# Seven fetches of down-projection weights moved from the gated stage to the attention stage of a one-layer hybrid decoder step, with thirteen converted-weight slots and the first two gate weights interleaved

## Chip, cores, metric

One Trainium2 chip, 8 cores, each with its own inputs and outputs and no exchange between them. The time of a run is that of the slowest core, in microseconds (us). All data is 32-bit floating point.

## What is computed

One layer on 1024 prompt tokens and 8 sample tokens, model width 1024, gated width 2816:

```
h = RMSNorm(x);  [q | f | i | g | u] = h @ w_in
A (4 heads): f = lb + (1-lb)*sigmoid(f);  S_t = diag(f_t) S_{t-1} + (1-f_t) outer i_t
             o = RMSNorm_head(S_t^T silu(q_t)) * sigmoid(g)
B (4 groups): trailing mean over 2/4/8/16 tokens minus the token, per-group map, scale
x = x + concat(A, B) @ w_out
x = x + CrossAttn(RMSNorm(x), memory K/V)         # 4 heads, 256 memory tokens
x = x + (silu(a) * b) @ w_ffn_out,   [a | b] = RMSNorm(x) @ w_ffn_in
y = RMSNorm(x)
```

Outputs are y for prompt and samples, the new recurrent states, the last 15 pooling inputs, and the memory keys and values.

## The kernel before, in words

**Split over cores.** Each core owns 128 prompt tokens and one sample token (129 columns, `NC`). To have its own recurrent state without an exchange, each also computes gates f and values i for up to 896 earlier tokens (`PRE`). The program is the same on all cores.

**Weights.** Every weight is cut into units of 128 x 1024 elements, 512 KB: f, q, i, g, u (4 each), mk (8), out (8), cq (8), mv (8), co (8), ffn (44: a stripe of a and one of b for each f of 22), down (22). TensorE consumes them in that order. They are fetched by SyncE into a ring of ten slots `raw` (`load_upto`, line 322): the load of a unit waits on the counter `used` until the unit ten places ahead of it in the ring has been consumed. SyncE's instructions are one queue, so a fetch or store written between two calls of `load_upto` stands between those loads.

**Exact products.** A product that needs more precision than one pass of TensorE gives is made of three: high*high, high*low, low*high. ScalarE copies a raw weight to its rounded high part (`w_hi`), VectorE subtracts to get the low part (written over the raw slot, except for the f units). Units of f, i, mk and mv are treated so (`SPLIT`), and the first 17 down units (`TU`). The other units are used as they are, eight matmuls each (line 1134).

**Head.** The gate products of heads 0 and 1 run first, block by block of x (`xp`, eight blocks k of 448 KB, block 0 in two halves): `forget` (line 1139). The weight units 0 and 1 come in pieces: two blocks of each by ScalarE's own queue (line 502), the next two of each from SyncE (line 340), the rest as ring loads (line 331). ScalarE rounds each piece (508, 525, 486) and each block of x (521), VectorE makes the low parts (754, 763, 733, 758), and TensorE's product for block k waits for both. After eight blocks come the products on `xog` (line 1155).

**Attention stage.** cq, memory values mv (with softmax and the sample token's attention between), then co. The memory keys and values are stored (lines 380 and 383) as their tiles are complete. The region that begins at c0 held tiles of the recurrence and of pooling, which have all been read by the time out has been computed.

**Gated stage.** 22 passes f of two units each (line 1134), one bank of eight each. VectorE scales the pair (`ab`, 1066), ScalarE applies silu (690), VectorE multiplies to `s` (1026); `s_hi` (686) and `s_lo` (1031) are the parts of s. TensorE's pass f waits only for `ab` of pass f - 8.

**Down stage.** The first 768 outputs are computed token by row: 17 units in three products (lines 1455 to 1457), 22 row blocks k. Four row blocks take three units. The other 256 outputs take the last units, unsplit (line 1489). A split down unit j is prepared in two or three steps: VectorE first accumulates the sample token's share from the raw weight (`sample_part`, 1046), ScalarE makes the high part (`down_hi`, 682), VectorE the low part (`down_part`, 1058). `DOWN_AT` says in which passes f the first eight are prepared; the others follow behind the last pass. For j from `LATE` = 12 the sample share comes after all low parts. Units j < 6 (`EXTRA`) don't go through the ring: they have tiles of their own, `extra`, fetched between the ring loads of the gated stage (line 388), the first one behind the load of ffn+12. The high parts have 12 slots (`THIGH`), `t_hi` first and then `w_hi`. After line 1487 the sample share is added in, and the final norm follows.

## Time and profile before

| | us |
|---|---|
| median of 3 runs (367.08 to 389.3) | 367.98 |
| the profiled execution | 366.93 |
| its span on the slowest core, core 0 | 365.2 |
| its spans on the other cores | 361.2 to 364.9 |
| busy: TensorE matmul / weight load | 353.4 / 331.3 |
| busy: VectorE / ScalarE / GpSimd | 191.4 / 125.6 / 32.0 |
| moved by the DMA engines | 82.59 MB, mean 226 GB/s |

The span runs from the first to the last instruction of a core. Busy times are unions of an engine's instructions; the ends of matmuls are modelled, so a small wait of TensorE can be hidden in them, and it is safer to read the starts. Each matmul on 32-bit data is recorded as two. A bracket at the end of a timeline row gives the idle time ahead of it and what ended it.

### The profile page before, as it was taken

The page shows a single profiled execution, that of the slowest core. Times are in us where ns is not written, and L with a number is a line of the kernel's source. Part 1 is how long each engine was busy: PE and PEld are TensorE (multiplying, and loading weights), DVE is VectorE, ACT ScalarE, POOL GpSimd, SP SyncE. Part 2 cuts the span into 40 slices and gives each one's busy share as a digit, 9 for nine tenths or more (in the row PEclk, how much of TensorE's full clock was granted, in tenths as well). Part 3 has the DMA queues.
Part 4 walks back from the last instruction along what each step waited for, and adds up shares of the span by engine and source line. Part 5 has one row for each costly group of instructions (what it writes and reads, how often), then busy time and mean ns, then how long its engine had stood idle before and what let it go on. Part 6 is the DMA issues. An engine that isn't in the chain of part 4 may idle for free.

```text
span 365.2 us, 6070 instructions; the slowest of 8 cores (361.2 to 365.2 us)
## 1 busy us (share of the span) xinstructions
PE 353.4 (97%) x2536; PEld 331.3 (91%) x2536; DVE 191.4 (52%) x311; ACT 125.6 (34%) x215; POOL 32.0 (9%) x49
## 2 busy tenths in 40 slices
PE   7799999999999999999999999999999999999894
PEld 7699899888879999999998889999999998998694
DVE  2561189975003589630455663142218429389983
ACT  3646794073112396010042342003114113249012
POOL 1010031080000018000300000120000000000000
PEclk9999999999999999999999999999999999999998
DMA  7999983600008897869999763999999999997801
GB/s 142 328 314 321 315 270 117 176 0 2 0 0 215 206 316 118 256 196 246 313 333 331 209 184 108 298 273 291 327 345 333 319 312 328 336 336 231 243 2 59
DMA packets 24534, 82.59 MB, mean 226 GB/s; under 512 B 4265, under 2 KB 5033, under 8 KB 23483
## 3 DMA queue, kind: packets, MB, share of 16 engines
q1 hardware_dynamic: 24075, 81.68, 74.1%
q10 hardware_dynamic: 432, 0.52, 0.4%
q8 instruction: 20, 0.33, 0.4%
q14 instruction: 7, 0.06, 0.1%
HBM read 78.98 MB, written 3.21 MB: 225 GB/s over the span
## 4 chain that ended last, share of the span: by engine, by line
PE 79%; DMA 11%; DVE 4%; issue 2%; ACT 2%; SPq 1%; DVEq 0%
PE pm L1134 31%; PE pm L1145 9%; DMA raw<-in_weights 9%; PE pm L1237 4%; PE pm L1236 4%; PE pm L1235 4%; DMA xp<-in_x_before 3%; DVE sacc L1046 2%; PE pm L1294 2%; PE pm L1295 2%; PE pm L1296 2%; PE pm L1374 2%; PE pm L1489 2%; PE pm L1375 2%; PE pm L1376 2%; PE pm L1155 2%
## 5 line engine op out<-in xcount | busy, mean ns | idle before, releaser
L1134 PE MATMUL pm<-xg,raw 128*128 128x129 f32 x832 | 94.5, 275 | 0.8 <-DMA raw<-in_weights 0.8
L1134 PEld LDWEIGHTS pm<-xg,raw 128*128 128x128 f32 x832 | 93.5, 191 | 1.5 <-DMA raw<-in_weights 0.7
L486 ACT ACTIVATE w_hi<-raw 128x1024 fp32r<-128x1024 f32 (+1 forms) x24 | 23.8, 1017 | 48.1 <-DMA raw<-in_weights 34.3
L1145 PE MATMUL pm<-xp_hi,w_hi 128*128 128x448 f32 x128 | 30.9, 371 | 2.4 <-ACT xp_hi L521 2.2
L733 DVE TENSOR_TENSOR w_lo<-raw,w_hi 128x1024 fp32r<-128x1024 f32 x20 | 25.3, 1278 | 8.7 <-ACT w_hi L486 8.3
L1145 PEld LDWEIGHTS pm<-xp_hi,w_hi 128*128 128x128 f32 x128 | 23.5, 188 | 5.2 <-ACT xp_hi L521 1.8
L1066 DVE TENSOR_TENSOR ab<-pm,rb 128x258 f32<-128x258 f32 x22 | 9.2, 423 | 32.8 <-PE pm L1134 27.6
L1134 PE MATMUL pm<-xog,raw 128*128 128x129 f32 (+1 forms) x192 | 23.2, 278 | 0.0
L690 ACT ACTIVATE ab<-ab 128x129 f32<-128x129 f32 x22 | 6.8, 312 | 47.2 <-DVE ab L1066 47.2
L1134 PEld LDWEIGHTS pm<-xog,raw 128*128 128x128 f32 x192 | 22.7, 191 | 0.0
L1235 PE MATMUL pm<-w_hi,xp_hi 128*128 128x512 f32 x56 | 21.9, 391 | 0.0
L1237 PE MATMUL pm<-w_lo,xp_hi 128*128 128x512 f32 x56 | 21.8, 390 | 0.0
L1236 PE MATMUL pm<-w_hi,xp_lo 128*128 128x512 f32 x56 | 21.8, 389 | 0.0
L1046 DVE SCALAR_TENSOR_TENSOR sacc<-raw,s,sacc 128x512 f32<-128x512 f32 (+1 forms) x28 | 17.3, 616 | 3.1 <-DMA raw<-in_weights 0.9
L1294 PE MATMUL pm<-mem_hi,w_hi 128*128 128x256 f32 x64 | 18.7, 293 | 0.0
L1296 PE MATMUL pm<-mem_hi,w_lo 128*128 128x256 f32 x64 | 18.1, 283 | 0.0
L1295 PE MATMUL pm<-mem_lo,w_hi 128*128 128x256 f32 x64 | 18.1, 283 | 0.0
L1145 PE MATMUL pm<-xp_lo,w_hi 128*128 128x448 f32 x64 | 17.1, 366 | 0.0
L973 DVE TENSOR_TENSOR xo<-pm,xo 128x129 f32<-128x129 f32 (+2 forms) x8 | 3.4, 427 | 22.9 <-PE pm L1134 22.9
L571 ACT ACTIVATE vt<-pm,rt 128x512 f32<-128x512 f32 x8 | 5.5, 684 | 28.6 <-PE pm L1237 28.6
L457 POOL TENSOR_TENSOR xsq<-xo 128x129 f32<-128x129 f32 (+2 forms) x8 | 6.8, 848 | 90.3 <-DVE xo L973 90.3
L1134 PE MATMUL pm<-ao,raw 128*128 128x129 f32 x128 | 14.5, 275 | 0.0
(286 smaller groups left out, 652.3 us busy)
## 6 DMA issues: line engine op xcount, KB each, us to landing
raw<-in_weights SPq DMA_DIRECT2D x118, 512.0 KB, 11.4
xp<-in_x_before SPq DMA_DIRECT2D x7, 448.0 KB, 11.1
xt<-in_x_rows SPq DMA_DIRECT2D x3, 1024.0 KB, 20.8
extra<-in_weights SPq DMA_DIRECT2D x6, 512.0 KB, 13.9
xt<-in_x_rows SPq DMA_DIRECT2D x2, 512.0 KB, 21.0
mem<-in_mem SPq DMA_DIRECT2D x1, 1024.0 KB, 6.7
kc<-in_cache_k SPq DMA_DIRECT2D x1, 1024.0 KB, 8.3
vc<-in_cache_v SPq DMA_DIRECT2D x1, 1024.0 KB, 10.0
```

The source lines that it names most:

```text
L486: act.activation(w_hi[high(m)][:, blocks, :], raw[n % NSLOT][:, blocks, :], ACT.Copy).then_inc(hi_made, 1)
L733: dve.tensor_tensor((w_hi[4 + n % 2] if n < 4 else w_lo[n % NSLOT])[:, blocks, :], raw[n % NSLOT][:, blocks, :], w_hi[high(m)][:, blocks, ...
L1046: dve.scalar_tensor_tensor(out, w, s[:, k, OWN:NC], out, ALU.mult, ALU.add).then_inc(part_added, 1)
L1066: dve.tensor_tensor(ab[f % 4][:, :, :], bank[f % 8].rearrange("p (a c) -> p a c", a=2)[:, :, 0:NC], rb3[:, :].unsqueeze(1).to_broadcast([P ...
L1134: last = pe.matmul(out, raw[u % NSLOT][:, k, :], x[:, k, cols], start=k == 0, stop=k == KB - 1)
L1145: last = pe.matmul(bank[F_BANK[h] + n][:, 0:HC], w, (xp_hi, xp_hi, xp_lo)[m][:, k, cols], start=k == 0 and m == 0, stop=k == KB - 1 and m ...
L1235: pe.matmul(out, xh, wh, start=k == 0, stop=False)
L1236: pe.matmul(out, xl, wh, start=False, stop=False)
L1237: last = pe.matmul(out, xh, wl, start=False, stop=k == KB - 1)
L1294: pe.matmul(out, whi(u, k), mem_hi[:, k, :], start=k == 0, stop=False)
L1295: pe.matmul(out, whi(u, k), mem_lo[:, k, :], start=False, stop=False)
L1296: last = pe.matmul(out, wlo(u, k), mem_hi[:, k, :], start=False, stop=k == KB - 1)
```

## The change

Four things, in the order of the diff's weight.

1. `EXTRA` goes from 6 to 7. The extra units are fetched in the attention stage: three (`EARLY`) behind the load of co+1, four behind that of co+5, into tiles that begin at c0. The fetches and their two waits in the gated stage are gone, and the fetch of the gain rows (`grow`) now stands right behind the store of the memory values.
2. `DOWN_AT` has eleven passes instead of eight, (4, 5, 7, 8, 10, 11, 13, 18, 19, 20, 21), so six split units instead of nine are prepared after the last pass. High slots are 13, `w_hi` first.
3. To make room, the tiles of the gated stage (`ab`, `s`, `s_lo`), `ao` and `t_hi` move to the region at b0; small tiles of the end move.
4. Units 0 and 1 are stored side by side, block by block, in memory and in one tile `pair`. They come in five pieces (blocks 0; 1; 2-3; 4-5; 6-7): the first by ScalarE's queue, the second ahead of block 1 of x, the third ahead of block 2, the last two ahead of block 4. TensorE waits for pieces at k = 1, 2, 4 and 6. As `pair` covers ring slots 0 and 1, every reuse waits for at least two used units.

```diff
-HEAD, MIDDLE = 2, 4
+PIECES = ((0, 1), (1, 2), (2, 4), (4, 6), (6, 8))
-EXTRA = 6
-THIGH = 12
+EXTRA = 7
+THIGH = 13
+EARLY = 3
...
+        pair = put("pair", [P, KB, 2, P], at=raw_at[0])
...
-        ab = [put(f"ab{n}", [P, 2, NC], at=c0 + 1056 * n) for n in range(4)]
-        s_lo = put("s_lo", [P, FB, OWN], F32R, at=c0 + 4224)
-        s = put("s", [P, FB, NC], at=c0 + 15488)
+        ab = [put(f"ab{n}", [P, 2, NC], at=b0 + 11264 + 1056 * n) for n in range(4)]
+        s_lo = put("s_lo", [P, FB, OWN], F32R, at=b0)
+        s = put("s", [P, FB, NC], at=b0 + 32768)
...
-        ao = put("ao", [P, KB, NC], at=c1)
+        ao = put("ao", [P, KB, NC], at=b0)
...
-        extra = [put(f"extra{n}", [P, KB, P], at=b0 + 4096 * n) for n in range(EXTRA)]
-        t_hi = [put(f"t_hi{n}", [P, KB, P], F32R, at=b0 + 4096 * (EXTRA + n)) for n in range(6)]
+        extra = [put(f"extra{n}", [P, KB, P], at=c0 + 4096 * n) for n in range(EXTRA)]
+        t_hi = [put(f"t_hi{n}", [P, KB, P], F32R, at=b0 + (15488 if n < 4 else 44128 - 4 * 4096) + 4096 * n) for n in range(THIGH - NHIGH)]
...
+        def pair_piece(n):
+            a, b = PIECES[n]
+            row = t["weights"][a // 4]
+            return pair[:, a:b, :, :].rearrange("p k n c -> p (k n c)"), row[:, a % 4 * 2 * P:(a % 4 + b - a) * 2 * P]
...
         def down_high(j):
-            return (t_hi + w_hi)[j % THIGH]
+            return (w_hi + t_hi)[j % THIGH]
...
-                        sp.wait_ge(used, unit_at(ring(n) - NSLOT) + 1)
-                    sp.dma_start(*unit(n, slice(MIDDLE if n < 2 else 0, KB))).then_inc(raw_in[ring(n) % NSLOT], 16)
+                        sp.wait_ge(used, max(unit_at(ring(n) - NSLOT) + 1, 2))
+                    sp.dma_start(*(pair_piece(3 + n) if n < 2 else unit(n, slice(0, KB)))).then_inc(raw_in[ring(n) % NSLOT], 16)
...
-                if k == 2:
-                    for n in range(2):
-                        sp.dma_start(*unit(n, slice(HEAD, MIDDLE))).then_inc(middle_in[n], 16)
+                if k < 3:
+                    sp.dma_start(*pair_piece(k)).then_inc(head_in[k], 16)
...
             sp.dma_start(t["mem_k"], kT[:, :, :]).then_inc(stored, 16)
+            def load_extra(a, b):
+                for n in range(a, b):
+                    sp.dma_start(extra[n][:, :, :], t["weights"][DOWN + n].rearrange("p (k c) -> p k c", k=KB)).then_inc(extra_in[a > 0], 16)
+            load_upto(FIRST["co"] + 1)
+            load_extra(0, EARLY)
+            load_upto(FIRST["co"] + 5)
+            load_extra(EARLY, EXTRA)
             load_upto(FIRST["ffn"] + 3)
             sp.wait_ge(mv_evac, 4)
             sp.dma_start(t["mem_v"], vnat[:, :, :]).then_inc(stored, 16)
-            load_upto(FIRST["ffn"] + 12)
-            sp.wait_ge(stored, 6 * 16)
-            sp.wait_ge(xr_made, 2 * len(GROUPS))
-            for n in range(EXTRA):
-                sp.dma_start(extra[n][:, :, :], t["weights"][DOWN + n].rearrange("p (k c) -> p k c", k=KB)).then_inc(extra_in[n // 3], 16)
-                load_upto(FIRST["ffn"] + 16 + 4 * n)
             sp.dma_start(grow[:, :], t["g_rows"]).then_inc(small_in, 16)
             load_upto(UNITS - 1)
...
-            for n in range(2):
-                act.dma_start(raw[n][:, 0:HEAD, :], t["weights"][n].rearrange("p (k c) -> p k c", k=KB)[:, 0:HEAD, :]).then_inc(head_in[n], 16)
+            act.dma_start(*pair_piece(0)).then_inc(head_in[0], 16)
...
-                if k == HEAD:
-                    pe.wait_ge(head_lo, 4)
-                if k == MIDDLE:
-                    for h in range(2):
-                        parts_ready(F_UNIT[h])
+                if k in (1, 2):
+                    pe.wait_ge(head_lo, k + 1)
+                if k in (4, 6):
+                    parts_ready(F_UNIT[k // 2 - 2])
...
-DOWN_AT = (8, 9, 10, 13, 14, 15, 20, 21)
+DOWN_AT = (4, 5, 7, 8, 10, 11, 13, 18, 19, 20, 21)
...
+    fs = stripes(f)
+    pair = fs[0:2].reshape(2, P, KB, P).transpose(1, 2, 0, 3).reshape(P, 2, D).transpose(1, 0, 2)
```

## Rows read from the trace of the kernel before

Start times are us from the span's start. "(x8)" or "x8" counts instructions.

**Rows 1.** The list of cores: span and mean granted clock
```profile
core 0: 365.2 us, clock 0.995
...
core 6: 361.2 us, clock 0.997
```

**Rows 2.** The page's busy time of each engine, us, share of the span, instructions
```profile
PE 353.4 (97%) x2536; PEld 331.3 (91%) x2536; DVE 191.4 (52%) x311; ACT 125.6 (34%) x215; POOL 32.0 (9%) x49
```

**Rows 3.** Timeline of TensorE, head: start, us, line, operation, count, idle before
```profile
11.44 1.89 PE L1145 MATMUL pm<-xp_hi,w_hi 128*128 128x448 f32 x8 [1.45 <-ACT xp_hi L521]
...
14.88 1.89 PE L1145 MATMUL pm<-xp_hi,w_hi 128*128 128x448 f32 x8 [0.73 <-ACT xp_hi L521]
```

**Rows 4.** Chain of work that ended last, head: start, us, what
```profile
3.60 10.06 DMA xp<-in_x_before
```

**Rows 5.** Line 1155, first and last start: core 0, then core 6
```profile
L1155 PE MATMUL pm<-xog,raw x64: 271/275/275, 29.8 to 48.2; 128*128 128x129 f32 x64
...
L1155 PE MATMUL pm<-xog,raw x64: 271/275/275, 27.7 to 46.1; 128*128 128x129 f32 x64
```

**Rows 6.** Lines 1448, 1465, 1487 of core 0, then 1448, 1465 of core 5
```profile
L1448 PE MATMUL pm<-xacc,ones x2: 275/275/275, 248.7 to 248.8; 128*128 128x129 f32 x2
...
L1465 PE MATMUL pm<-ident,xo x6: 272/272/273, 327.5 to 328.0; 128*128 128x128 f32 x6
...
L1487 PE MATMUL pm<-ident,sacc x6: 272/272/273, 355.8 to 356.3; 128*128 128x128 f32 x6
...
L1448 PE MATMUL pm<-xacc,ones x2: 275/275/275, 247.1 to 247.2; 128*128 128x129 f32 x2
...
L1465 PE MATMUL pm<-ident,xo x6: 272/272/273, 324.2 to 324.8; 128*128 128x128 f32 x6
```

**Rows 7.** Chain of work that ended last, attention stage: start, us, what
```profile
207.05 3.45 PE pm L1393 x16
...
227.39 21.50 PE pm L1134 x192
```

**Rows 8.** Windows: us, busy PE, PEld, DVE, ACT, POOL, clock, DMA share, GB/s
```profile
216.00:223.00 7.00, 7.00 (x37) 5.82 (x36) 4.11 (x3) 1.19 (x3) 0.00 (x0) 1.00 0.05 22
...
240.00:260.00 20.00, 20.00 (x181) 20.00 (x180) 6.02 (x15) 3.81 (x10) 1.01 (x2) 1.00 0.99 306
...
280.00:300.00 20.00, 20.00 (x182) 20.00 (x181) 8.23 (x19) 3.59 (x11) 0.00 (x0) 1.00 0.99 315
```

**Rows 9.** Timeline of SyncE's queue: start, us, line, fetch or store
```profile
231.43 0.43 SPq L383 DMA_DIRECT2D out_mem_v<-vnat  x1
...
247.56 0.52 SPq L388 DMA_DIRECT2D extra<-in_weights  x1
```

**Rows 10.** Ring loads, line 331, landing: 195 to 245 us, then 230 to 305
```profile
DMA to landing us min/median/max: 4.7/9.0/12.9
...
DMA to landing us min/median/max: 6.4/13.1/17.5
```

**Rows 11.** Timeline of TensorE, down stage
```profile
335.52 0.39 PE L1455 MATMUL pm<-w_hi,s_hi 128*128 128x512 f32 x1
...
336.56 0.28 PE L1455 MATMUL pm<-w_hi,s_hi 128*128 128x256 f32 x1
...
340.60 0.39 PE L1455 MATMUL pm<-w_hi,s_hi 128*128 128x256 f32 x1 [1.43 <-DVE w_lo L1058]
...
341.06 0.39 PE L1455 MATMUL pm<-w_hi,s_hi 128*128 128x512 f32 x1
```

**Rows 12.** Timeline of VectorE, gated stage's end and down stage
```profile
306.30 0.42 DVE L1066 TENSOR_TENSOR ab<-pm,rb 128x258 f32<-128x258 f32 x1
...
310.14 0.42 DVE L1066 TENSOR_TENSOR ab<-pm,rb 128x258 f32<-128x258 f32 x1
...
337.36 1.92 DVE L1046 SCALAR_TENSOR_TENSOR sacc<-raw,s,sacc 128x256 f32<-128x256 f32 x3
...
340.46 5.22 DVE L1058 TENSOR_TENSOR extra_lo<-raw,t_hi 128x1024 fp32r<-128x1024 f32 x5
```

More of the change, by code:

```diff
@@ L237, in hybrid_core @@
         raw_in = [sem(f"raw_in{n}") for n in range(NSLOT)]
-        head_in = [sem(f"head_in{n}") for n in range(2)]
-        middle_in = [sem(f"middle_in{n}") for n in range(2)]
+        head_in = [sem(f"head_in{n}") for n in range(3)]
         head_hi, head_lo = sem("head_hi"), sem("head_lo")
@@ L484, in hi_upto @@
                         act.wait_ge(used, m - 3 if m < 8 else max(SPLIT[m - NHIGH] + 1, 4))
-                    blocks = slice(MIDDLE if n < 2 else 0, KB)
-                    act.activation(w_hi[high(m)][:, blocks, :], raw[n % NSLOT][:, blocks, :], ACT.Copy).then_inc(hi_made, 1)
+                    if n < 2:
+                        a, b = PIECES[3 + n]
+                        act.activation(pair_hi[:, a:b, :, :], pair[:, a:b, :, :], ACT.Copy).then_inc(hi_made, 1)
+                    else:
+                        act.activation(w_hi[high(m)][:, :, :], raw[n % NSLOT][:, :, :], ACT.Copy).then_inc(hi_made, 1)
                     made[0] += 1
@@ L519, in _ @@
                 else:
+                    if k < 3:
+                        head_part(k)
                     act.wait_ge(xp_in[k], 16)
                     act.activation(xp_hi[:, k, :], xp[:, k, :], ACT.Copy, scale=g_mix[:, k:k + 1]).then_inc(xp_hi_made, 1)
[L522 to L525 removed]
                 if k == 3:
@@ L729, in lo_upto @@
                     dve.wait_ge(hi_made, m + 1)
-                    blocks = slice(MIDDLE if n < 2 else 0, KB)
-                    if n in (2, 3):
-                        dve.wait_ge(used, n - 1)
-                    dve.tensor_tensor((w_hi[4 + n % 2] if n < 4 else w_lo[n % NSLOT])[:, blocks, :], raw[n % NSLOT][:, blocks, :],
-                                      w_hi[high(m)][:, blocks, :].bitcast(F32), ALU.subtract).then_inc(lo_made, 1)
+                    if n < 2:
+                        a, b = PIECES[3 + n]
+                        dve.tensor_tensor(pair_lo[:, a:b, :, :], pair[:, a:b, :, :], pair_hi[:, a:b, :, :].bitcast(F32),
+                                          ALU.subtract).then_inc(lo_made, 1)
+                    else:
+                        if n < 4:
+                            dve.wait_ge(used, n - 1)
+                        dve.tensor_tensor((w_hi[4 + n % 2] if n < 4 else w_lo[n % NSLOT])[:, :, :], raw[n % NSLOT][:, :, :],
+                                          w_hi[high(m)][:, :, :].bitcast(F32), ALU.subtract).then_inc(lo_made, 1)
                     made[0] += 1
@@ L750, in _ @@
             for k in range(KB):
-                if k == 0:
-                    for n in range(2):
-                        dve.wait_ge(head_hi, n + 1)
-                        dve.tensor_tensor(w_hi[4 + n][:, 0:HEAD, :], raw[n][:, 0:HEAD, :], w_hi[n][:, 0:HEAD, :].bitcast(F32),
-                                          ALU.subtract).then_inc(head_lo, 1)
+                if k < 3:
+                    a, b = PIECES[k]
+                    dve.wait_ge(head_hi, k + 1)
+                    dve.tensor_tensor(pair_lo[:, a:b, :, :], pair[:, a:b, :, :], pair_hi[:, a:b, :, :].bitcast(F32),
+                                      ALU.subtract).then_inc(head_lo, 1)
                 for n, cols in enumerate((slice(0, HC), slice(HC, PRE)) if k == 0 else (slice(0, PRE),)):
@@ L1122, in whi @@
             def whi(u, k):
-                return w_hi[high(INDEX[u])][:, k, :]
+                return pair_hi[:, k, u, :] if u < 2 else w_hi[high(INDEX[u])][:, k, :]
             def wlo(u, k):
-                return (w_hi[4 + u % 2] if u < 4 else w_lo[u % NSLOT])[:, k, :]
+                return pair_lo[:, k, u, :] if u < 2 else (w_hi[4 + u % 2] if u < 4 else w_lo[u % NSLOT])[:, k, :]
             def stripe(u, out, x, cols=slice(0, NC), ready=None):
@@ L1154, in own_forget @@
                 for k in range(KB):
-                    last = pe.matmul(out, raw[F_UNIT[h]][:, k, :], xog[:, k, own], start=k == 0, stop=k == KB - 1)
+                    w = pair[:, k, h, :] if h < 2 else raw[F_UNIT[h]][:, k, :]
+                    last = pe.matmul(out, w, xog[:, k, own], start=k == 0, stop=k == KB - 1)
                 last.then_inc(made_, 1)
```

26 lines of the change are left out of this document (9 added, 17 removed).

## The prediction, as put down before the changed kernel was run

> **What bounds the kernel now.** I read the core list first. Core 0 is the slowest at 365.2 us, core 6 the fastest at 361.2, both within half a per cent of full clock [rows 1]. So 4.0 us separate cores that run the same program on the same amount of data; whatever separates them is waiting and not work.
>
> Then the page's busy line: TensorE is busy for 353.4 of 365.2 us [rows 2]. A change that leaves the matmuls alone can only win where TensorE waits, so the second reading is a list of those places. It is made by landmarks that every core passes: the first product on xog (line 1155), the sum at line 1448 early in the gated stage, the transposes at line 1465 in the down stage, and those at 1487 near the end.
>
> Start to line 1155 takes 29.8 us on core 0 and 27.7 on core 6 [rows 5]. From there to line 1448 core 0 needs 248.7 - 29.8 = 218.9 us, and so does every other core within 0.1: nothing in the middle waits. From 1448 to 1465 core 0 needs 327.5 - 248.7 = 78.8, core 5 only 324.2 - 247.1 = 77.1. From 1465 to 1487 core 0 needs 355.8 - 327.5 = 28.3 [rows 6]; the rest to the end is 365.2 - 355.8 = 9.4 [rows 1, 6]. The three places with losses are the head, the gated stage and the down stage.
>
> **Head.** TensorE's rows show gaps of 1.45 and 0.73 us ahead of blocks 1 and 2 of x [rows 3]. The second ends when block 2 has landed, 10.06 us after its issue [rows 4], and is converted. From 14.88 to 29.8 there are six blocks at 2.49 us each [rows 3, 5]. If x were never late, eight blocks would start at 7.3 (11.44 less the gap of 1.45 and 2.7 us of block 0) and end at 27.2: 2.6 us is the most the head can give.
>
> **Gated stage.** The pace is 21.50 / 192 = 0.112 us a record [rows 7], two records a matmul, eight matmuls a weight unit: 1.79 us a unit, 3.58 us a pair. Loads of 512 KB at that pace ask for 524 / 1.79 = 293 GB/s. From 240 to 300 us the DMA engines are busy all the time, at 306 and 315 GB/s [rows 8]. The six extra fetches start at 247.56 [rows 9] and come on top of the 293. Landing after issue then takes 13.1 us in the median and 17.5 at most, where it took 9.0 and at most 12.9 between 195 and 245 us [rows 10]. The ring is ten units deep, 17.9 us: the longest landings eat all of it, and that is the 1.7 us which core 0 loses against core 5.
>
> **Down stage.** A row block takes 1.04 us when nothing waits (335.52 to 336.56). The two blocks from 336.56 to 341.06 take 4.50, with a wait of 1.43 on VectorE's low part in the second [rows 11]: 4.50 - 2.1 = 2.4 us lost. VectorE has nine units to prepare after the gated stage; the twelfth (j = 11) begins at 337.36 and is ready at 340.5 [rows 12], when TensorE had wanted it since about 339.2, the start of that wait.
>
> **The change, part by part.**
>
> Extras in the attention stage: seven 512 KB fetches leave the gated stage (six from the list, one out of the ring) and stand between the loads of co. They have no wait of their own; SyncE pays seven issues of about 0.5 us [rows 9]. Behind the first three stand the loads co+2 to co+5. Those wait for memory-value matmuls that end at 207.05 anyway, and co+2 is needed two units after 227.39, at 231 [rows 7]. The engines move 22 GB/s between 216 and 223 us [rows 8], so there is room: seven fetches at 315 GB/s are 3.67 MB, 11.7 us. Cost nothing; without that room, the 24 us between issue and use of co+2 cover it.
>
> What the gated stage gains: its demand falls to 293 GB/s, below what both saturated stretches carry. The memory-value store at 231.43 [rows 9] and the gain rows, now fetched right behind it, are 1.4 MB and delay the ring by 4.6 us at 306 GB/s, beside the lead of 17.9. I take the stall of core 0 as gone: 1.7 us. Bounds 0 (something else holds the rate down) and 1.7 (core 5 is at the floor: 40 units at 1.79, five row blocks and the sum are 77.1).
>
> The Trainium skill (HBM Reference, its table and the paragraph behind it) gives each of two streaming cores of a pair about 358 GB/s. The saturated stretches carry 306 and 315 [rows 8], so the trace is lower. By the page's figure the stage would have 22% to spare, by the rows 4 to 8%; the sum would be the same by either.
>
> Preparation moved into the gated stage: eleven units instead of eight, at f = 4, 5, 7, 8, 10, 11, 13 and 18 to 21. A pass of VectorE with a unit in it takes up to 310.14 - 306.30 = 3.84 us [rows 12], against 3.58 of TensorE, so four in a row fall 1.1 us behind at most. The bank wait of TensorE looks seven passes back: nobody waits for this. After the stage six units are left rather than nine. The stage ends at 322.2 now (five blocks of 1.05 ahead of line 1465) and would at 320.5; pass f = 18 can begin three pairs earlier, at 309.8. Four passes end at 325.2, the last rows at 326.1, j = 11 takes 3.2 us [rows 12] to 329.3, and the last five (5.22 us) end at 334.5. TensorE wants j = 11 at 339.2 less the 1.7 and the 0.7 that it waited earlier, so at 336.8. That is 7.5 us of slack where it was 1.3 late, so I take all 2.4 us; bounds 0 and 2.4. ScalarE makes the same conversions earlier, in a stage where it is mostly idle, and is done with j = 11 ahead of VectorE.
>
> Tiles moved (ab, s_lo, s, ao, t_hi), thirteen high slots, w_hi used first: no instruction more or less, each tile's former readers done. ScalarE's wait on the stores now comes at f = 4, about 256 us, 25 us after the last store's issue [rows 9]. Cost nothing; if the store took longer, the silu behind it would be late, with seven passes of cover.
>
> Gate weights side by side: units 0 and 1 come in five fetches (128, 128, 256, 256, 256 KB) instead of six. ScalarE's queue carries half as much, the other 128 KB stand in SyncE's queue ahead of block 1 of x. The bytes ahead of blocks 1 and 2 are the same, and block 2 stays the seventh issue. ScalarE and VectorE each save a small instruction off the path. The first product can start earlier and then waits for block 1 all the same. I take 0.2 us of gain. Bounds: a loss of 1.0 and a gain of 1.0, half of the 2.1 us by which cores 0 and 6 differ here for no reason in the program [rows 5]. The ring's first reuse waits for both units, 1.8 us later, for a weight used some 35 us afterwards: nothing.
>
> On the move between queues, the Trainium skill (DMA: Bandwidth & Descriptors, "Issuing engines are not separate DMA queues") says that fetches started by different engines share the same DMA engines. By it the move costs block 1 nothing, and only the issue 0.47 us later could show. No row of before tells these apart.
>
> **Sum, core 0.** 1.7 + 2.4 + 0.2 = 4.3; 365.2 - 4.3 = 360.9 us of span. The profiled execution took 366.93, 1.7 more than its span, so 362.6. The median of the runs shown is 367.98, 1.05 above the profiled one; carried over, **363.7 us**.
>
> **Rivals.**
>
> *The fetches stay late* (chance 0.09): the rate falls with the demand, as share 1.00 at only 306 GB/s allows [rows 8]. Against it: core 5 is at the floor today, with the extras. Gain 2.6: 365.4 us.
>
> *VectorE's lateness stays* (0.08), because the ring units for f = 18 to 21 land late. Gain 1.9: 366.1 us.
>
> *The same, past the point where it is slower* (0.05). The slot of unit j = 7 is free nine units before the stage ends, at 304.4. At a landing of 9.0 us it is there at 313.4, 3.6 us after f = 18 could begin, within the 7.5. At the earlier window's longest, 12.9 [rows 10], it is 7.5: just covered. Beyond 13.0 each microsecond is a stall, and beyond 13.0 + 4.3 = 17.3 the kernel is slower than before. The longest landing of before is 17.5 [rows 10], but with the extras in the way. At 20 us the stall is 7.0, net 2.7 slower: 370.7 us.
>
> *Nothing happens* (0.05): the slowest core loses the same elsewhere, 368.0.
>
> *The head gives its most* (0.04): 2.6 instead of 0.2, so 361.3.
>
> **How the numbers follow.** The forecast keeps 0.69; its own range is 362.7 to 364.9, from the head's bounds with 0.2 us for the median. The range 361.8 to 366.9 takes in the first two rivals and leaves out about 0.15. Two per cent, about what a measurement of this kernel can tell from no change, is 7.4 us. All losses together are 1.7 + 2.4 + 2.6 = 6.7, so even full success stays within it: faster 0.04. Slower by 7.4 needs landings near 25 us or a wait not seen here: 0.03. Same 0.93.
>
> **What the new profile would show.** Lines 1448 to 1465 in 77.1 us on every core, with no fetch wait at line 1134; 1465 to 1487 in 26, with no wait on the low part; landings in the gated stage of about 9 us or less; units 0 to 6 prepared at f = 4 to 13 without waiting for their fetch; far more than 22 GB/s from 216 to 223 us; line 1155 reached between 27.5 and 29.8. I would be wrong if the fetch rate drops with demand, if a wait appears at co, or if x lands later.

## The result and the profile after

The ratio of the changed kernel to the kernel before is 0.9875, with an interval of 0.9847 to 0.9902: 1.25% faster, inside the two per cent. Against the median of 367.85 us of the kernel before in the same comparison that is 363.2 us; the prediction said 363.7. The all-run medians (384.35 after, 367.85 before) can't be set against each other, because in many executions of any version some cores run TensorE at a lower granted clock for part of the span; all rows and means below are of cores at a mean clock above 0.99, unless a reading doesn't depend on it.

Where all eight cores ran so, the slowest core's span was 365.2 us in the mean before (16 executions) and 361.0 after (4): 4.2 us less, where the sum had 4.3. In the two profiled executions the difference is only 365.2 - 361.6 = 3.6: 1.9 from the gated stage and 2.4 from the down stage, less 0.6 for a later head (30.4 against 29.8) and 0.1 at the end.

The list of cores of the changed kernel's profiled execution, against [rows 1]:

```profile
core 2: 359.1 us, clock 0.998
...
core 7: 361.6 us, clock 0.997
```

Core 7 is the slowest undisturbed core, and the rows below are its own unless another is named. Its landmarks, from the view of one line, first and last start. Line 1155 is now 1164, 1448 is 1456, 1465 is 1473, 1487 is 1495; compare [rows 5, 6]:

```profile
L1164 PE MATMUL pm<-xog,pair x32: 272/275/275, 30.4 to 33.8; 128*128 128x129 f32 x32
...
L1456 PE MATMUL pm<-xacc,ones x2: 275/275/275, 249.3 to 249.4; 128*128 128x129 f32 x2
...
L1473 PE MATMUL pm<-ident,xo x6: 271/272/273, 326.2 to 326.8; 128*128 128x128 f32 x6
...
L1495 PE MATMUL pm<-ident,sacc x6: 273/273/273, 352.1 to 352.7; 128*128 128x128 f32 x6
```

Made into stretches, with the same four lines read on all cores of both profiles:

| stretch | before | after |
|---|---|---|
| start to line 1164 | 27.7 to 29.8, mean 28.7 | 27.7 to 30.4, mean 28.5 |
| to line 1456 | 218.9 (cores 1 and 3: 219.8, 219.6) | 218.9 (core 5: 219.6) |
| gated stage, to line 1473 | 77.1 to 79.0 | 76.9 to 77.0 |
| down stage, to line 1495 | 27.9 to 29.0 | 25.9 to 26.0 |
| to the end | 9.4 to 9.7 | 9.4 to 9.8 |

(Cores 0 and 1 of the changed kernel's profile are left out of the second row.) The spread over the cores is gone from the gated and the down stage. It is left in the head (2.7 us), with 0.7 on one core in the second stretch and 0.4 at the end. That is the reading to keep: a wait that depends on transfers shows as a spread over the cores. It doesn't show a wait that is the same on all of them.

**Transfers.** SyncE's queue now has the seven down fetches between loads of the ring, and the store and the gain rows side by side, against [rows 9]:

```profile
196.19 1.99 SPq L390 DMA_DIRECT2D extra<-in_weights  x3
207.61 2.88 SPq L338 DMA_DIRECT2D raw<-in_weights  x4
210.53 2.17 SPq L390 DMA_DIRECT2D extra<-in_weights  x4
...
231.96 0.45 SPq L398 DMA_DIRECT2D out_mem_v<-vnat  x1
232.45 0.43 SPq L399 DMA_DIRECT2D grow<-in_g_rows  x1
```

Windows of the same core, columns as in [rows 8]:

```profile
216.00:223.00 7.00, 7.00 (x37) 5.76 (x36) 4.29 (x4) 1.18 (x2) 0.00 (x0) 1.00 0.95 326
240.00:260.00 20.00, 20.00 (x182) 20.00 (x181) 5.90 (x14) 3.81 (x10) 1.12 (x3) 1.00 0.99 291
260.00:280.00 20.00, 20.00 (x182) 20.00 (x181) 15.48 (x33) 6.86 (x16) 0.00 (x0) 1.00 1.00 337
280.00:300.00 20.00, 20.00 (x182) 20.00 (x181) 12.57 (x27) 5.40 (x13) 0.00 (x0) 1.00 0.99 316
```

The stretch from 216 to 223 us went from 22 to 326 GB/s, so the bytes did move there, and TensorE is as busy in it as before. The gated stage still shows a share of 0.99 to 1.00. The highest of these windows moves 337 GB/s; the 358 GB/s that the Trainium skill (HBM Reference, its table) gives each core of a streaming pair is again not reached. Landings of the ring loads (line 338), issued from 230 to 305 us on core 7 and on core 3, then from 300 to 330 us on core 7, to be set against [rows 10]:

```profile
DMA to landing us min/median/max: 5.3/8.6/13.1
...
DMA to landing us min/median/max: 7.1/10.9/15.1
...
DMA to landing us min/median/max: 5.0/5.8/6.9
```

The medians over the undisturbed cores are 8.3 to 10.9 us, the longest 15.1. The last stretch says more: there the landing was 12.2/13.5/16.3 on core 0 of the kernel before.

**VectorE** at the end of the gated stage and in the down stage, against [rows 12]:

```profile
310.43 0.43 DVE L1074 TENSOR_TENSOR ab<-pm,rb 128x258 f32<-128x258 f32 x1 [2.75 <-PE pm L1142]
...
320.55 1.23 DVE L1066 TENSOR_TENSOR w_lo<-raw,t_hi 128x1024 fp32r<-128x1024 f32 x1
...
328.32 1.23 DVE L1066 TENSOR_TENSOR w_lo<-raw,t_hi 128x1024 fp32r<-128x1024 f32 x1 [0.31 <-ACT t_hi L691]
...
330.60 4.28 DVE L1066 TENSOR_TENSOR extra_lo<-raw,w_hi 128x1024 fp32r<-128x1024 f32 x4
```

Pass f = 18 starts at 310.43 (309.8 in the prediction; the 0.6 is the later head of this core), j = 11 is ready at 328.32 + 1.23 = 329.5 (329.3), the last one at 330.60 + 4.28 = 334.9 (334.5).

**TensorE**, first in the head, then in the down stage, against [rows 3, 11]:

```profile
10.94 1.06 PE L1153 MATMUL pm<-xp_hi,pair_hi 128*128 128x448 f32 x4 [1.03 <-ACT xp_hi L534]
...
15.41 1.06 PE L1153 MATMUL pm<-xp_hi,pair_hi 128*128 128x448 f32 x4 [1.76 <-ACT xp_hi L534]
...
331.46 0.40 PE L1463 MATMUL pm<-t_hi,s_hi 128*128 128x512 f32 x1
...
337.05 0.28 PE L1463 MATMUL pm<-t_hi,s_hi 128*128 128x256 f32 x1
```

Unit j = 7 begins at 331.46. A row block has 768 / 128 = 6 blocks of 128 outputs and takes 1.05 us; a unit has eight and takes 1.4 us, so j = 11 begins 4 x 1.4 later, at 337.05. It was ready at 329.5: 7.5 us of slack, the very figure of the prediction. No row of the down stage has a wait. Two waits of weight are left on this core: the 1.03 + 1.76 = 2.8 us in the head, and one that neither the prediction nor its rows name:

```profile
PE pm L1170 <- POOL zero L420: 1.8, 1, 1.8
```

It lies ahead of the first product, for the tile `zero` that GpSimd writes, and is 1.8 us on every undisturbed core before (line 1161 there) and after, so it has no part in the difference.

### The profile page after: what moved, and what is told of

The parts are those of the page before. It is cut to its first block, busy times and chain, and to the rows that moved or that the text cites. A ratio compares the mean times of both kernels' runs of the same rounds, so it can differ in the third digit from the quotient of the medians.

```text
span 382.4 us, 6067 instructions; the slowest of 8 cores (359.1 to 382.4 us)
## 1 busy us (share of the span) xinstructions
PE 374.9 (98%) x2536; PEld 352.6 (92%) x2536; DVE 191.0 (50%) x310; ACT 125.5 (33%) x214; POOL 32.0 (8%) x49
## 4 chain that ended last, share of the span: by engine, by line
PE 95%; DMA 2%; ACT 1%; DVE 1%; SPq 0%; issue 0%
PE pm L1142 40%; PE pm L1153 10%; PE pm L1245 4%; PE pm L1243 4%; PE pm L1244 4%; PE pm L1302 2%; PE pm L1304 2%; PE pm L1303 2%; PE pm L1382 2%; PE pm L1463 2%; PE pm L1464 2%; PE pm L1465 2%; PE pm L1384 2%; PE pm L1383 2%; PE pm L1270 2%; PE pm L1497 2%
## 5 line engine op out<-in xcount | busy, mean ns | idle before, releaser
L1142 PEld LDWEIGHTS pm<-xg,raw 128*128 128x128 f32 x832 | 96.0, 196 | 0.0
L498 ACT ACTIVATE w_hi<-raw 128x1024 fp32r<-128x1024 f32 x22 | 22.7, 1053 | 54.5 <-DMA raw<-in_weights 36.6
L1142 PE MATMUL pm<-xog,raw 128*128 128x129 f32 (+1 forms) x192 | 26.7, 306 | 0.0
L1142 PEld LDWEIGHTS pm<-xog,raw 128*128 128x128 f32 x192 | 26.3, 216 | 0.0
L1243 PE MATMUL pm<-w_hi,xp_hi 128*128 128x512 f32 x56 | 24.3, 435 | 0.0
L1244 PE MATMUL pm<-w_hi,xp_lo 128*128 128x512 f32 x56 | 24.2, 433 | 0.0
L1245 PE MATMUL pm<-w_lo,xp_hi 128*128 128x512 f32 x56 | 24.2, 433 | 0.0
L1142 PE MATMUL pm<-y,raw 128*128 128x129 f32 x128 | 17.2, 307 | 0.0
L1142 PEld LDWEIGHTS pm<-y,raw 128*128 128x128 f32 x128 | 17.2, 223 | 0.0
L1153 PE MATMUL pm<-xp_hi,w_hi 128*128 128x448 f32 x64 | 16.0, 371 | 0.0
L885 DVE TENSOR_SCALAR vt<-pm,rb 128x512 f32<-128x512 f32 x1 | 0.8, 752 | 28.7 <-PE pm L1250 28.7
## 6 DMA issues: line engine op xcount, KB each, us to landing
extra<-in_weights SPq DMA_DIRECT2D x7, 512.0 KB, 12.2
```

The costliest lines, as they stand in the source:

```text
L498: act.activation(w_hi[high(m)][:, :, :], raw[n % NSLOT][:, :, :], ACT.Copy).then_inc(hi_made, 1)
L1142: last = pe.matmul(out, raw[u % NSLOT][:, k, :], x[:, k, cols], start=k == 0, stop=k == KB - 1)
L1153: last = pe.matmul(bank[F_BANK[h] + n][:, 0:HC], w, (xp_hi, xp_hi, xp_lo)[m][:, k, cols], start=k == 0 and m == 0, stop=k == KB - 1 and m ...
L1243: pe.matmul(out, xh, wh, start=k == 0, stop=False)
L1244: pe.matmul(out, xl, wh, start=False, stop=False)
L1245: last = pe.matmul(out, xh, wl, start=False, stop=k == KB - 1)
```

## The experiments

The landmarks are taken in the same way in each. A "mean span" is over the cores at a clock above 0.99 in all executions of the version.

### Down stage: the early fetch against the passes

**One: the early fetch kept, the passes as before.**

```diff
-DOWN_AT = (4, 5, 7, 8, 10, 11, 13, 18, 19, 20, 21)
+DOWN_AT = (8, 9, 10, 13, 14, 15, 20, 21)
```

> The changed kernel with the eight old passes of DOWN_AT (8, 9, 10, 13, 14, 15, 20, 21); the seven fetches stay in the attention stage. My theory (the loss in the down stage comes from nine units left to VectorE): the gated stage from the sum to the transposes takes 76.9 to 77.1 us as in the changed kernel, and the stretch from the transposes to those of sacc takes 27 us: with the ring units on time VectorE gets through pass 21 earlier than before, but four units of 3.2 us each still stand ahead of j = 12, so 1 to 1.5 us of the 2.4 return. Rival (the loss came from late landings alone): the stretch stays at 25.9 with the old passes. Time about 1 to 1.5 us above the changed kernel, ratio to before near 0.991.

Measured: gated stage 76.9 to 77.0 on every undisturbed core, down stage 27.2 to 27.3. Core 2, the list of what TensorE waited for:

```profile
PE pm L1463 <- DVE w_lo L1066: 1.1, 1, 1.1
```

So with the weights on time, 27.25 - 25.95 = 1.3 us come from the units that the old passes leave to VectorE. As the early fetch alone brings the gated stage to 76.9 to 77.0, the passes have no part in that stage's gain.

**Two: the passes as before, and the seven fetches late as before** (the lines below replace the early calls; tiles and head stay changed).

```diff
-            load_upto(FIRST["co"] + 1)
-            load_extra(0, EARLY)
-            load_upto(FIRST["co"] + 5)
-            load_extra(EARLY, EXTRA)
...
+            load_upto(FIRST["ffn"] + 12)
+            for n in range(EXTRA):
+                sp.dma_start(extra[n][:, :, :], t["weights"][DOWN + n].rearrange("p (k c) -> p k c", k=KB)).then_inc(extra_in[n >= EARLY], 16)
+                load_upto(FIRST["ffn"] + 16 + 4 * n)
```

> The changed kernel with both moves undone: the seven fetches go between the ring loads of the gated stage again (behind ffn+12, +16, ... +36) and DOWN_AT has its eight old passes. What stays of the change is the side-by-side gate weights and the moved tiles. My theory: it is the kernel before but for the head, so 78 to 79 us from the sum to the transposes on the cores that lose today, about 28 us to the transposes of sacc, and a time 0 to 0.5 us below before (ratio 0.998 to 1.0). Rival (the head carries a good part of the gain): ratio 0.995 or less, with line 1164 reached a microsecond or more earlier than line 1155 is before.

Measured: gated stage 77.0 to 79.3, down stage 28.7 to 29.7, mean span 363.5 us against 360.7 of the version above on the same chip. Core 2:

```profile
PE pm L1463 <- DVE w_lo L1066: 2.2, 2, 1.4
...
PE pm L1142 <- DMA raw<-in_weights: 1.6, 3, 0.6
```

The two waits of the kernel before are both back. TensorE waits for nothing but weights in the gated stage, so the stall there is made by the fetches; the tiles and the head have no part in it. The time was a miss: the version was expected at or just below the kernel before and was 1.6 us above it (363.5 against 361.9 in the mean span on the same chip), with a down stage of 29.2 us in the mean where that kernel has 28.2. It isn't the kernel before but for the head: seven fetches are late and not six, and they share semaphores otherwise. Unit 3 waits for the fetch of unit 6, so VectorE stood for 13.1 to 14.5 us on the undisturbed cores, here core 2:

```profile
304.67 1.93 DVE L1054 SCALAR_TENSOR_TENSOR sacc<-extra,s,sacc 128x512 f32<-128x512 f32 x3 [14.54 <-DMA extra<-in_weights]
```

In the kernel before such a wait is 6.8 us on core 0 and 5.4 on core 5. That this makes the longer down stage is likely and was not tested by itself.

**Three: the new passes, and the seven fetches late.** The edit is that of version two without its DOWN_AT, so that only the place of the fetches differs from after:

```diff
-            load_extra(0, EARLY)
...
-            load_extra(EARLY, EXTRA)
...
+            load_upto(FIRST["ffn"] + 12)
...
+                load_upto(FIRST["ffn"] + 16 + 4 * n)
```

> The changed kernel with the seven fetches between the ring loads of the gated stage, but with the eleven new passes. VectorE and ScalarE then wait for the fetches in the passes f = 4 to 13. My theory: TensorE's seven passes of cover hide that, the gated stage loses its 1 to 1.9 us again, and the down stage keeps 25.9 to 26.5, since the list of passes alone decides that: ratio near 0.993. Rival (both moves are needed together): units are prepared so late that the wait on the low part is back, 27 us or more in the stretch to the transposes of sacc, ratio near 0.998.

Measured, on cores 2 to 7: far off. The gated stage took 88.6 to 91.0 us, the down stage 29.7 to 29.8. Units 3 to 6 share one semaphore, so unit 3, wanted at pass f = 8, waits for the fetch of unit 6, and that is issued at 288.4. Core 5, SyncE's queue:

```profile
288.40 0.45 SPq L397 DMA_DIRECT2D extra<-in_weights  x1
```

VectorE:

```profile
272.59 0.75 DVE L1051 TENSOR_SCALAR sacc<-extra,s 128x512 f32<-128x512 f32 x2 [14.11 <-DMA extra<-in_weights]
...
283.75 0.28 DVE L1039 TENSOR_TENSOR s_lo<-s,s_hi 128x128 fp32r<-128x128 f32 x1
304.85 1.93 DVE L1054 SCALAR_TENSOR_TENSOR sacc<-extra,s,sacc 128x512 f32<-128x512 f32 x3 [20.81 <-DMA extra<-in_weights]
```

TensorE:

```profile
295.76 4.74 PE L1142 MATMUL pm<-xg,raw 128*128 128x129 f32 x41
308.42 11.82 PE L1142 MATMUL pm<-xg,raw 128*128 128x129 f32 x74 [7.92 <-DVE ab L1074]
```

Windows, the clock is the third figure from the end:

```profile
296.00:302.00 6.00, 4.50 (x41) 4.31 (x39) 0.00 (x0) 0.00 (x0) 0.00 (x0) 1.00 0.99 322
...
304.00:308.00 4.00, 0.00 (x0) 0.00 (x0) 2.91 (x5) 1.06 (x1) 0.00 (x0) 0.50 1.00 328
308.00:312.00 4.00, 3.58 (x16) 3.58 (x17) 3.86 (x10) 1.97 (x5) 0.00 (x0) 0.50 1.00 325
...
320.00:330.00 10.00, 10.00 (x77) 10.00 (x77) 9.62 (x26) 4.96 (x14) 0.00 (x0) 0.81 0.82 237
```

Four things are to be read. The weight lands 304.85 - 288.40 = 16.4 us after its issue. VectorE stops at 284.0 and TensorE goes on until 300.5, so 16.5 us of cover were left. The seven passes that TensorE may run ahead are 7 x 3.58 = 25.1 us; the other 8.6 had gone with the first wait, of 14.1 us, where unit 0 at pass f = 4 stood for the fetch of unit 2. A wait of 20.8 outlasts what is left by 4.3, VectorE has 3.6 us of work between its end and the next `ab`, and so TensorE idles for 7.9 us. After that its granted clock falls to 0.50, the lower of its two levels, for the first matmuls after the wait (16 records in the 3.6 us from 308.4, where the pace of [rows 7] makes 32). And after a short return it stays at 0.81 to the end, so that down stage and tail are slow too; no run shows why it stays there. On this core 7.9 us of waiting cost 91.0 - 77.0 = 14.0 us of gated stage. The expectation that the cover hides the fetches was wrong in the waits that it has to hide, 14.1 and 20.8 us one after the other; the cover had the expected size.

**Five: fetches late, passes later** (5, 7, 9, 11, 13, 15, 17 and 18 to 21), with a semaphore for each fetch.

```diff
-DOWN_AT = (4, 5, 7, 8, 10, 11, 13, 18, 19, 20, 21)
+DOWN_AT = (5, 7, 9, 11, 13, 15, 17, 18, 19, 20, 21)
...
-        return (extra_in[0], 16 + 48) if u < DOWN + EARLY else (extra_in[1], 16 + 16 * (EXTRA - EARLY))
+        return extra_sem[u - DOWN], 32
```

> The changed kernel with the seven fetches between the ring loads of the gated stage (one behind each of ffn+12, +16, ... +36), a semaphore of its own for each, and the passes (5, 7, 9, 11, 13, 15, 17, 18, 19, 20, 21): eleven units as in the changed kernel, each in a pass that begins some 4 us after its fetch should land. It asks whether the list of passes could have given the down stage's 2.4 us without the early fetches. My theory: yes in part. The gated stage shows the old stall, 77.5 to 79 us, and the ring units for passes 18 to 21 land 13 to 17 us after issue, at or beyond the 13.0 us that VectorE's slack bears, so the down stretch takes 26 to 28 us and the whole is 2 to 3 us slower than the changed kernel. Rival (only the number of units left after the stage counts): down stretch 25.9 as in the changed kernel.

Measured: ratio 0.9991 (0.9971 to 1.0011), gated stage 77.4 to 79.9, down stage 27.2 to 27.6, one wait of 1.0 to 1.5 us on the low part. VectorE waits 8.7 to 10.4 us here for unit 7, the first of the ring, which is more than the slack of 7.5. Against the kernel before, the eleven passes alone are worth next to nothing in total: the down stage is 0.8 us shorter in the mean, the gated stage 0.6 longer. With versions one and two this makes the table of the down stage:

| down stage, us | old passes | eleven passes |
|---|---|---|
| six fetches late, in two semaphores of three (before) | 27.9 to 29.0, mean 28.2 | |
| seven late, in semaphores of three and four | 28.7 to 29.7, mean 29.2 (version two) | |
| seven late, a semaphore each | | 27.2 to 27.6, mean 27.4 (version five, its own passes) |
| seven early | 27.2 to 27.3 (version one) | 25.9 to 26.0 (after) |

The last row is a clean step of 1.3 us for the passes. Late fetches leave the down stage 1.4 us longer than after even with eleven passes. So each of the two causes that make VectorE late (too many units left, and ring units that land late) keeps a wait alive alone, and only both changes get it clear of TensorE. Whether they add up stays open, as no version has late fetches, the old passes and a semaphore for each fetch: from the kernel before, the steps are 1.0 and 0.8 alone and 2.3 together; from version two, 2.0 and 1.8 alone and 3.3 together.

### Is it bandwidth, and where does it tip?

**Seven: the changed kernel, with the late traffic put back as fetches that nobody uses.** Six down units are fetched again into spare tiles at the old places; every weight in use still comes early.

```diff
+            load_upto(FIRST["ffn"] + 12)
+            for n in range(6):
+                load_spare(n)
+                load_upto(FIRST["ffn"] + 16 + 4 * n)
```

> The changed kernel with six more fetches of 512 KB into unused places at the very positions of the ring where the kernel before had its extra fetches (behind ffn+12, +16, ... +32); their data is not used, everything else is as changed. It restores the traffic alone. Theory (the gated stage's loss is bandwidth: 293 GB/s plus the extras is more than the engines carry): ring loads land in a median of about 13 us again, the stretch from the sum to the transposes goes from 76.9 to between 77 and 79 on different cores, and the units for passes 18 to 21 come late enough for 0 to 2 us of wait in the down stage. Rival (the loss came from the waits and their order in SyncE's queue): 76.9 on every core.

Measured: gated stage 77.6 to 79.4, mean 78.4, where the kernel before had 77.1 to 79.0 with a mean of 78.2; down stage 25.9 to 26.5; ratio 0.9919 (0.9895 to 0.9943), from two executions. Core 6, landings from 230 to 305 us:

```profile
DMA to landing us min/median/max: 11.5/14.1/18.2
```

and its waits:

```profile
PE pm L1159 <- DMA raw<-in_weights: 1.5, 2, 0.8
```

The same bytes without any use bring the whole gated loss back, and the landings with it (14.1 in the median against 8.6 on core 7 of the changed kernel). The two waits of the kernel before and the use of the weights are excluded as causes. Their places in SyncE's queue came back with the bytes, so the half microsecond that each issue takes there is not excluded by itself.

The landings also tell where the stall begins. Over the sixteen cores of the kernel before and this version, the gated stage grows with the longest landing from 230 to 305 us: 77.1 and 77.3 us at 15.9; 77.6 to 78.0 at 16.4 to 16.7; 78.5 to 78.9 at 17.2 to 17.6; 79.0 at 17.8; 79.4 at 18.2. So it begins near 15.9, 2 us short of the 17.9 that ten slots make, and then costs about one for one. In the changed kernel the longest landing is 15.1, which is 0.8 below it. No run shows where the 2 us go.

**Six: six unused fetches in a burst just ahead of the down units of the ring**, to push those landings over the threshold of 13.0 us.

```diff
+            load_upto(DOWN - 1)
+            for n in range(6):
+                load_spare(n)
             load_upto(UNITS - 1)
```

> The changed kernel with six more fetches of 512 KB into unused places, issued right ahead of the ring load of down unit 7; their data is not used. It tests the bound in the prediction beyond which late landings cost time. Landings in the late gated stage are 5.8 us in the changed kernel; six fetches at 310 GB/s add 10.1, so unit 7 lands about 16 us after its issue and the next ones nearly as late. Theory (slack runs out at a landing of 13.0 us, and each microsecond beyond is a stall): gated stage stays at 77.0, the down stretch grows from 25.9 to about 28.5 to 29, with a wait on the low part of unit 11 or before. Rival (VectorE catches up, or the wait moves to another unit with more cover): less than 1 us more.

Measured: ratio 1.0009 (0.9983 to 1.0034), down stage 27.7 to 31.2, mean 29.5; mean span 362.8 us. VectorE waited 9.2 us for unit 7 on core 1 and 11.2 on core 3. Less the slack of 7.5 that makes 1.7 and 3.7; TensorE waited 1.6 and 3.3. On all eight cores the two agree within 0.5, and in version seven, where VectorE waits 7.1 to 8.0 us, TensorE waits 0 to 0.4. In version five, which prepares the units in other passes, 8.7 to 10.4 us went with waits of only 1.0 to 1.5, so the 7.5 belongs to the passes of the changed kernel. VectorE of core 3:

```profile
319.85 1.60 DVE L1070 SCALAR_TENSOR_TENSOR sacc<-raw,s,sacc 128x512 f32<-128x512 f32 x2 [11.16 <-DMA raw<-in_weights]
```

and its TensorE:

```profile
333.97 0.50 PE L1479 MATMUL pm<-t_hi,s_hi 128*128 128x512 f32 x1 [0.71 <-DVE w_lo L1082]
...
335.01 0.40 PE L1480 MATMUL pm<-t_hi,s_lo 128*128 128x512 f32 x1
335.24 0.39 PE L1481 MATMUL pm<-w_lo,s_hi 128*128 128x512 f32 x1
338.22 0.39 PE L1479 MATMUL pm<-t_hi,s_hi 128*128 128x256 f32 x1 [2.58 <-DVE w_lo L1082]
...
340.23 0.63 PE L1479 MATMUL pm<-t_hi,s_hi 128*128 128x512 f32 x1
340.66 0.63 PE L1480 MATMUL pm<-t_hi,s_lo 128*128 128x512 f32 x1
```

The slack held. The threshold as a landing didn't: unit 7 itself landed 13.1 us after its issue on core 1 and 15.2 on core 3, over all cores 13.1 to 15.2, which by the rule "each microsecond beyond 13.0" makes 0.1 to 2.2, and TensorE waited 1.6 to 3.3. Part of it is that the burst takes 3.3 to 4.3 us of SyncE's queue, so that unit 7 is also issued later: on core 3 at 304.63, where the pace of the loads ahead of it makes 302.5.

The price of a wait did not stay one for one. Core 1 lost 27.7 - 26.0 = 1.7 us for a wait of 1.6, but core 3 lost 31.2 - 26.0 = 5.2 for 3.3. The missing 1.9 us are in the last two rows: matmuls of 512 columns 0.43 us apart, against 0.23 ahead of the second wait (335.01 to 335.24). Windows of core 3:

```profile
335.00:340.00 5.00, 2.42 (x11) 1.76 (x10) 4.49 (x6) 4.99 (x7) 0.00 (x0) 0.91 0.98 285
340.00:345.00 5.00, 5.00 (x24) 4.35 (x23) 4.70 (x7) 1.89 (x3) 0.00 (x0) 0.75 0.30 111
```

The granted clock stood at 0.50 in single-microsecond windows from 340 to 342 us, after the wait of 2.58. The length of the wait doesn't decide this alone. Core 2, after a wait of 2.58 too, then core 4, after 2.16:

```profile
339.00:342.00 3.00, 2.99 (x19) 2.73 (x20) 2.90 (x3) 3.00 (x5) 0.00 (x0) 1.00 0.47 145
...
339.00:342.00 3.00, 3.00 (x13) 2.71 (x12) 2.90 (x3) 2.27 (x3) 0.00 (x0) 0.50 0.81 247
```

The clock fell to 0.50 on cores 0, 3, 4 and 6 (longest waits of 2.58, 2.58, 2.16 and 2.58 us), for 3 us or a little more, and they lost 1.7 to 2.1 us beyond the waiting. It stayed at 1.00 on cores 1, 2, 5 and 7 (1.60, 2.58, 2.42 and 2.19), which lost 0.1 to 0.5. The Trainium skill (TensorE: Matmul & The Clock Gate, "Part 1: The HAM clock gate") lists the lower clock as the state of an idle TensorE. Version three and the first four cores agree, the other four came through their waits at the full clock.

### The head

**Nine: the fourth part undone,** the two gate units fetched and converted apart, in six fetches, as before; all else as after. **Ten: the changed kernel again** on the same chip.

```diff
-PIECES = ((0, 1), (1, 2), (2, 4), (4, 6), (6, 8))
+HEAD, MIDDLE = 2, 4
...
-            act.dma_start(*pair_piece(0)).then_inc(head_in[0], 16)
+            for n in range(2):
+                act.dma_start(raw[n][:, 0:HEAD, :], t["weights"][n].rearrange("p (k c) -> p k c", k=KB)[:, 0:HEAD, :]).then_inc(head_in[n], 16)
```

> The change with its fourth part undone: the first two gate units are fetched and converted one by one in six fetches, as in the kernel before; the down fetches, the moved tiles, the thirteen high slots and the preparation passes are as after. Theory (head worth about 0.2 us in the mean over the cores): start to own_forget 28.5 to 28.9 in the mean over eight cores, 1448/1465-type intervals 77.0 and 26.0, ratio to before 0.988 to 0.989, which is 0.0005 to 0.001 above the kernel after and hardly separable. Rival (side by side costs the head something on the slowest core): slowest head under 29.9 and the ratio equal to or below the one of after, 0.986 to 0.9875. Rival (the head gain is a whole microsecond): ratio 0.991.

> The changed kernel itself, on the same chip as the version without the gate pair, so that the two can be set against the same runs of before. Expected: gated stage 77.0, down stage 26.0 on every undisturbed core, head mean 28.2 to 28.7, ratio to before 0.9875 within its interval of 0.985 to 0.990.

Measured: the two are compared by their mean spans, which are 359.8 us (24 cores) without the pair and 358.95 (22) with it, a difference of 0.8 with a doubled standard error of 0.5. Gated and down stage are alike, 77.0 and 25.9. Line 1164 is reached at 28.45 us without the pair and at 27.7 with it, in the mean over the eight cores of each profiled execution. The fastest head with the pair, core 5:

```profile
L1164 PE MATMUL pm<-xog,pair x32: 274/275/275, 26.6 to 30.0; 128*128 128x129 f32 x32
```

That is below the 27.2 which the prediction worked out for blocks that are never late, by 0.6: the first product starts at 6.94 and not at 7.3, and the eight blocks take 19.7 us and not 19.9. Over all profiled executions with the changed head (eight versions, 64 cores) the mean is 28.15; with the old head (two, 16 cores) 28.6. The two estimates of what the pair is worth in the mean over cores are 0.4 and 0.8 us. The first has a doubled standard error of 0.5, and the changed kernel's own two profiles are 0.8 apart (28.5 and 27.7), so that a gain is likely and its size isn't settled. But the slowest core of an execution, which sets the time, read 30.4 without the pair (version nine), and 30.4 and once 31.4 with it. How much of the gain reaches the kernel's time stays open.

**Four and eleven: one lead piece for each of blocks 0 to 3,** instead of one for blocks 2 and 3 together.

```diff
-PIECES = ((0, 1), (1, 2), (2, 4), (4, 6), (6, 8))
+PIECES = ((0, 1), (1, 2), (2, 3), (3, 4), (4, 6), (6, 8))
```

> The changed kernel with the gate weights of blocks 2 and 3 as two fetches, each ahead of its own block of x, so that 128 KB less stand ahead of block 2 of x. If what is left in the head is the bytes ahead of block 2 (DMA moves about 300 GB/s there), line 1164 is reached about 0.4 us earlier in the mean over cores. If it is how the fetches of eight cores happen to fall, or the fixed cost of one more fetch, no difference or 0.2 later. Everything behind line 1164 as in the changed kernel, ratio 0.986 to 0.988.

> The gate pair in one piece per block for blocks 2 and 3 (four lead pieces, not three), again, beside the changed kernel. Theory (block 2's arrival alone sets the head, the pieces matter little): head mean within 0.3 us of the changed kernel's, ratio 0.987. Rival (smaller pieces let block 2 start earlier): head mean 0.4 us lower and ratio 0.986.

Measured: heads of 28.2 and 28.1 in the mean over eight cores, mean spans 359.2 and 359.4 us. The changed kernel has 28.5 and 27.7, 359.7 and 358.95. No difference that holds.

**Eight: version four, and the gain rows multiplied in earlier** (VectorE's product of x4t and grow moved ahead of its wait for the turned blocks).

```diff
-            dve.tensor_tensor(x4t[:, :], x4t[:, :], grow[:, :], ALU.mult).then_inc(x4t_made, 1)
...
+            dve.tensor_tensor(x4t[:, :], x4t[:, :], grow[:, :], ALU.mult).then_inc(x4t_made, 1)
...
             dve.wait_ge(turned, 3)
```

> A candidate to beat the changed kernel: gate weights of blocks 2 and 3 in two pieces as in e4, and VectorE's product with the gain rows (0.96 us) moved ahead of its wait for the sample transposes, where it idles 2.57 us in the changed kernel, so that the last block's addition isn't queued behind it. Theory: 0.4 us in the head in the mean over cores (the undisturbed cores of e4 averaged 359.2 against 359.7) and 0.1 to 0.2 in the tail, 359.0 in the mean over undisturbed cores, ratio to before 0.985 to 0.987. Rival: nothing in the tail, because the last block's addition waits for TensorE anyway.

Measured: ratio 0.9898 (0.9877 to 0.9918), mean span 359.7 us where 359.0 was expected, the last stretch 9.3 to 9.4 us in place of 9.4 to 9.8. A tenth of a microsecond at the end doesn't show in the whole. No version was faster than the changed kernel by more than the comparison resolves.

## Why the prediction was right, and where it wasn't

- **Gated stage, 1.7 us on core 0.** Right: 78.8 us there before, 76.9 to 77.0 on every undisturbed core after. What it stood on, that the traffic of the down fetches makes the stall, was tested from both sides (versions two and seven). One figure in it was too generous: the lead is not the 17.9 us of ten slots, as the stall begins at a landing near 15.9. No term of the sum was taken from it.
- **Down stage, 2.4 us.** Right in size: 28.3 to 25.9. The path of VectorE that the prediction followed step by step came within 0.6 us at its start and 0.4 at its end, and the slack of 7.5 us is the measured one. The working had the earlier passes as the gain and landings of the ring units as its condition; versions one and five show that either without the other leaves the stage at 27.2 to 27.6.
- **Head, 0.2 us.** Not settled, and small either way: 0.2 between the means of the two profiles (28.7 and 28.5), 0.8 between versions nine and ten, 0.6 in the other direction on the slowest core of the profiled pair; all inside the bounds of 1.0. "The first product can start earlier and then waits for block 1 all the same" is what the rows show: the first product starts at 7.4 us in the mean over cores before and at 7.0 and 6.7 in the two profiles of the changed kernel, and block 1 is then late on 14 of their 16 cores. The floor of 27.2 was too high, as core 5 of version ten was at 26.6. The 0.5 us between 363.7 and 363.2 is within the interval of the result, which is 1.0 us either way, so that the sum's 4.3 can't be told from 4.8 by it.
- **"every other core within 0.1"** of 218.9 from the head to the gated stage was wrong of the kernel before already: cores 1 and 3 took 219.8 and 219.6. No term of the sum rests on it.
- **"landings in the gated stage of about 9 us or less"** failed in part: medians of 8.3 to 10.9, the longest 15.1, most of it behind the store and the gain rows: 11.9 in the median of core 7's loads from 240 to 250 us, falling to 6.0 from 290 to 305. They stay below the 15.9 at which a stall begins. The medians from 300 to 330 us, on which the slack rests, are 5.8 and 6.6 on cores 7 and 3.
- **Preparation moved, "nobody waits for this".** True where the fetch is early. Version three shows that the claim hangs on part one of the change: two waits of VectorE, 14.1 and 20.8 us, use up the seven passes of cover (25.1 us), and the new passes without the early fetch are the worst version of all.
- **"Beyond 13.0 each microsecond is a stall".** The slack of 7.5 us behind it held in versions six and seven, which keep the changed kernel's passes. As a landing time it was off: waits of 1.6 to 3.3 us where unit 7 landed 13.1 to 15.2 us after its issue, in part because the issue was late too. And the price can be higher: on four of eight cores the clock fell behind the wait and cost 1.7 to 2.1 us more. The rival's 7.0 us for a landing of 20 leaves that out.
- Issues of SyncE, moved tiles, thirteen slots and w_hi first: costed at nothing, and nothing showed; no version takes them out one by one. On core 7 TensorE has no wait on a transfer outside the head.

## What to carry to other kernels

Compare a stretch across cores before costing it: 77.1 on one core and 79.0 on another, with the same program, is a wait for transfers and tells the floor as well. When two causes make the same engine late, taking away one leaves the other's wait, so a fetch moved earlier and work moved earlier have to be judged together; and what each is worth alone depends on the version that it is measured from. A semaphore shared by several fetches makes the first wait for the last. A slack is best stated as how long the waiting engine may stand, for a given order of its work: with the changed kernel's passes that held on sixteen cores, where the landing time didn't. Waits of 1.6 to 2.6 us of TensorE cost their own length on four cores and about 2 us more on four others, by the slower clock behind them.

## What had not been expected of the hardware

- After waits of 2.16 to 2.58 us TensorE's granted clock was 0.50 for 3 us or a little more on four cores of version six, and it stayed at 1.00 on three others after 2.19 to 2.58. After one of 7.9 us (version three, core 5) it was 0.50 until 314 us and 0.81 from 320 us to the end.
- At 0.81, 512-column matmuls started 0.26 us apart (333.65, 333.91, 334.17 on core 5 of version three) instead of 0.235.
- The busy share of the DMA engines said nothing about whether the transfers kept up. From 300 to 320 us it was 0.99 at 291 GB/s on core 7 of the changed kernel, which is the demand, and 1.00 at 333 GB/s on core 0 before. The landing times did: 5.8 us in the median there against 13.5.
